# Two projection chunks of a hybrid encoder layer moved ahead of the state-space weight blocks, in loading, splitting and multiplying

### What is the reference?

```python
h = rms_norm(x, norm_g[0]) * (1.0 + scale) + shift
z = h @ w_in_even[0]
q, k, v, g_a, u, g_s = jnp.split(z, EVEN_SPLITS, axis=-1)
o_a = attn(rope(q), rope(k), v, sinks)             # softmax over own chunk and two before
bu = einsum('gpc,btgc->btgp', bbar, u)             # complex, 32 groups x 64 states
h_re, h_im = scan(abar, bu)                        # h[t] = abar * h[t-1] + bu[t]
y = gelu(einsum('gcp,btgp->btgc', c, h) + d * u)   # real part
a, gl = split(y @ w_glu + b_glu)
mixed = concat([o_a * silu(g_a), a * sigmoid(gl) * silu(g_s)])
x = x + gate * (mixed @ w_out_even[0])
```

### Which lines change?

`gs2` and `gs3` are loaded right after `gs1` and its `ada` pair, ahead of the eight `intra` and `cout` loads; the `ada` pair that stood between `gs2` and `gs3` now follows those eight. `gs2` is multiplied right after `gs1`, ahead of `outputs()`; `gs3` is multiplied at tile 1 of the loop in the place of `gs2`, and nothing at tile 2. ScalarE rounds `gs2` ahead of the tanh of `gs0` and `gs3` ahead of the tanh of `gs2`. GpSimd splits `gs2` ahead of its half of the states, and `gs3` after it, where it stood.

```diff
-AFTER_DENSE = ("q3", "ga0", "ga2", "ga3", "gs0", "gs1", "gs2", "gs3", "gs3", "out0_2", ...
+AFTER_DENSE = ("q3", "ga0", "ga2", "ga3", "gs0", "gs1", "gs3", "gs3", "gs3", "out0_2", ...
@@ loads()
     for name in DENSE:
-        if name == "gs2":
-            seq += [(x, i) for i in range(4) for x in ("intra", "cout")]
         if name == "out0_0":
             seq += [("glu", i) for i in range(4)]
         seq.append(("dense", INDEX[name]))
+        if name == "gs3":
+            seq += [(x, i) for i in range(4) for x in ("intra", "cout")]
@@ order(), which bank of PSUM each result takes
-    uses += scores(0) + [("gs0", ("gate", 5)), ("gs1", ("gate", 6))] + [(f"y{a}", ("gelu", a + 1)) for a in range(8)]
+    uses += scores(0) + [("gs0", ("gate", 5)), ("gs1", ("gate", 6)), ("gs2", ("gate", 7))] + [(f"y{a}", ("gelu", a + 1)) for a in range(8)]
     for t in range(4):
-        if t in (1, 2):
-            uses.append((f"gs{t + 1}", ("gate", 6 + t)))
+        if t == 1:
+            uses.append(("gs3", ("gate", 8)))
@@ TensorE
             project("gs1")
+            project("gs2")
             outputs()
             for t in range(4):
-                if t in (1, 2):
-                    project(f"gs{t + 1}")
+                if t == 1:
+                    project("gs3")
                 turn_probs(t)
@@ ScalarE
             round_to("gs1", 0)
             exps(0)
+            round_to("gs2", 0)
             gate_tanh("gs0", 4)
             gate_tanh("gs1", 5)
+            round_to("gs3", 0)
+            gate_tanh("gs2", 6)
             gelus()
             for t in range(4):
-                if t in (1, 2):
-                    round_to(f"gs{t + 1}", 1 if t == 1 else 0)
-                    gate_tanh(f"gs{t + 1}", 5 + t)
+                if t == 1:
+                    gate_tanh("gs3", 7)
@@ GpSimd
             split_to("ga2", 0)
             add_turned(3)
-            split_to("gs1", 0)
+            split_to("gs2", 0)
             (imaginary half of the states, last states)
             split_to("gs3", 0)
@@ VectorE
             gate("gs1", 5)
+            gate("gs2", 6)
             for t in range(4):
                 normalise(t)
-                if t in (1, 2):
-                    gate(f"gs{t + 1}", 5 + t)
+                if t == 1:
+                    gate("gs3", 7)
```

More of the change, by code:

```diff
@@ L73 @@
 ADA = [(0, 1), (0, 0), (0, 2), (1, 1), (1, 0), (1, 2)]
-AFTER_DENSE = ("q3", "ga0", "ga2", "ga3", "gs0", "gs1", "gs2", "gs3", "gs3", "out0_2", "out0_4", "out0_6", "c0", "c1", "c2", "c3")
+AFTER_DENSE = ("q3", "ga0", "ga2", "ga3", "gs0", "gs1", "gs3", "gs3", "gs3", "out0_2", "out0_4", "out0_6", "c0", "c1", "c2", "c3")
 def loads():
```

### What did one profiled run look like?

One profiled execution on the slowest core, in us unless ns is written; L12 is line 12 of the kernel. 1 busy time (PEld: TensorE's weight loads), 2 busy tenths in 40 slices (PEclk: granted clock), 3 DMA queues, 4 the chain that ended last, 5 costly groups with the idle time before them and its releaser, 6 DMA issues.

```text
span 584.2 us, 8925 instructions; the slowest of 8 cores (574.8 to 584.2 us)
## 1 busy us (share of the span) xinstructions
PE 484.6 (83%) x3481; PEld 400.0 (68%) x3483; DVE 350.3 (60%) x643; ACT 211.8 (36%) x394; POOL 276.3 (47%) x184
## 2 busy tenths in 40 slices
PE   2499858799789869988896969789969599999793
PEld 0176635578668647877655837578849499999793
DVE  6599899952584794496168055544237235544923
ACT  2352340653122535421331354334425425334330
POOL 4143341523537265686405030024764768788771
PEclk9999979597979969977857999679979799999997
DMA  7994844777951175424322716126861857545402
GB/s 228 296 314 125 235 57 112 206 148 137 237 144 38 54 202 185 149 108 146 144 96 85 219 70 216 62 84 214 288 256 36 270 182 255 183 158 177 126 1 75
DMA packets 39502, 92.29 MB, mean 158 GB/s; under 512 B 11220, under 2 KB 18164, under 8 KB 39316
## 3 DMA queue, kind: packets, MB, share of 16 engines
q1 hardware_dynamic: 31200, 81.06, 43.3%
q10 hardware_dynamic: 8260, 10.66, 8.1%
HBM read 81.57 MB, written 5.88 MB: 150 GB/s over the span
## 4 chain that ended last, share of the span: by engine, by line
PE 54%; DVE 20%; POOL 7%; DMA 6%; issue 6%; ACT 3%; SPq 1%; ACTq 1%; POOLq 0%; DVEq 0%
PE banks L516 12%; PE banks L517 11%; PE banks L518 11%; POOL pair L1354 3%; DMA raw<-in_ada 3%; PE banks L613 3%; PE banks L878 3%; DVE hl L1747 3%; PE banks L747 2%; PE banks L500 2%; DMA u_rows<-in_cols 2%; PE banks L585 2%; DVE ssm L1690 2%; DVE ts L1740 2%; PE banks L715 2%
## 5 line engine op out<-in xcount | busy, mean ns | idle before, releaser
L1354 POOL TENSOR_TENSOR pair<-raw,pair 128x1024 fp32r<-128x1024 f32 x66 | 159.7, 2439 | 131.6 <-ACT pair L927 131.6
L516 PE MATMUL banks<-hh,pair 128*128 128x264 f32 (+2 forms) x496 | 150.7, 304 | 17.4 <-POOL pair L1354 7.3
L517 PE MATMUL banks<-hl,pair 128*128 128x264 f32 (+2 forms) x496 | 147.0, 296 | 0.0
L518 PE MATMUL banks<-hh,pair 128*128 128x264 f32 (+2 forms) x496 | 146.5, 295 | 0.0
L516 PEld LDWEIGHTS banks<-hh,pair 128*128 128x128 f32 x496 | 97.6, 197 | 34.1 <-POOL pair L1354 12.9
L518 PEld LDWEIGHTS banks<-hh,pair 128*128 128x128 f32 x496 | 97.7, 197 | 0.8
L517 PEld LDWEIGHTS banks<-hl,pair 128*128 128x128 f32 x496 | 97.6, 197 | 0.6
L927 ACT ACTIVATE pair<-raw 128x1024 fp32r<-128x1024 f32 x66 | 67.8, 1053 | 34.2 <-DMA raw<-in_dense 28.6
L500 PE MATMUL banks<-raw,vecs 128*2 128x512 f32 x192 | 31.7, 740 | 24.6 <-DMA raw<-in_ada 24.5
L516 PE MATMUL banks<-pair,hh 128*128 128x512 f32 (+1 forms) x80 | 32.8, 410 | 0.0
L517 PE MATMUL banks<-pair,hh 128*128 128x512 f32 (+1 forms) x80 | 31.9, 399 | 0.0
(11 more groups left out here) (265 smaller groups left out, 943.3 us busy)
## 6 DMA issues: line engine op xcount, KB each, us to landing
raw<-in_dense SPq DMA_DIRECT2D x66, 512.0 KB, 4.4
raw<-in_ada SPq DMA_DIRECT2D x48, 512.0 KB, 5.8
u_rows<-frames_mem ACTq DMA_DIRECT2D x16, 256.0 KB, 5.0
raw<-ssm_scratch SPq DMA_DIRECT2D x8, 512.0 KB, 4.7
raw<-in_cols SPq DMA_DIRECT2D x5, 512.0 KB, 9.5
u_rows<-in_cols SPq DMA_DIRECT2D x4, 512.0 KB, 12.5
late<-in_fold SPq DMA_DIRECT2D x4, 512.0 KB, 10.1
late<-in_cols SPq DMA_DIRECT2D x4, 512.0 KB, 7.4
```

The lines of the kernel that those rows point to most:

```text
L516: pe.matmul(o, ah, bh, start=first_, stop=False)
L517: pe.matmul(o, ah, bl, start=False, stop=False)
L518: return pe.matmul(o, al, bh, start=False, stop=last_)
L1354: pool.tensor_tensor(lo, slot(("dense", n)), hi.bitcast(F32), ALU.subtract)\
```

### How long did it take before?

| what | value |
|---|---|
| median of 3 runs | 591.15 us (590.45 to 592.13) |
| profiled execution, its own time | 585.96 us, span of its slowest core (core 4) 584.2 us |
| spans of the 8 cores | 574.8 to 584.2 us |
| busy: PE, DVE, POOL, ACT | 83%, 60%, 47%, 36% |
| one rounding of a chunk, ACT L927 | 1053 ns |
| one split of a chunk, POOL L1354 | 2439 ns |
| one load of a dense chunk, from issue to landing | 4.4 us |
| stretch 300.0 to 315.4 us (`gs0`, `gs1`, scan, states) | PE busy 10.03, DVE 15.13, POOL 8.53 us, clock 0.83 |
| stretch 315.4 to 334.0 us (`outputs`) | PE busy 17.22, POOL 0.00 us, clock 0.84 |
| stretch 344.2 to 353.6 us (waiting for and multiplying `gs2`) | PE busy 4.33, POOL 5.65 us, clock 0.82 |
| stretch 353.6 to 381.4 us (rest of attention, turns) | PE busy 22.79 us, clock 0.78 |

### Did it help?

Run time went down by 0.74%.

The changed kernel takes 586.44 us (median of 8 runs, 583.53 to 589.09) against 589.98 us of the kernel before (median of 8 runs, 586.79 to 592.80). The ratio is 0.9926, 95% interval 0.9896 to 0.9955: 0.74% faster, or 4.4 us (2.7 to 6.1), while the two medians differ by 3.5 us. The predicted time was 586.2 us.

The account below looks back on a forecast made before the run. Two TensorE waits were taken to set the time: 5.44 us for the SSM states before `outputs()`, 5.11 us for the `gs2` split at tile 1. Terms -6.5 - 2.0 + 3.3 + 0.3 = -4.9 us gave 586.2 us, range 582.8 to 590.2.

Parts of the forecast that it names:

- Tile 1: At query tile 1, TensorE multiplies the already split `gs3` without waiting, so the turns start 6.5 us earlier.
- States later: Before the outputs, GpSimd's half of the states starts 3.5 us late behind the split of `gs2`: 3.3 us lost.
- A wait stays ahead of the outputs and their clock is low: Before the outputs, `gs2` matmuls fit into TensorE's wait at no cost; some 4 us of wait and a low clock stay.
- Tile 2: At query tile 2, the 3.1 us of `gs3` leave, but the turns then wait for the softmax: about 2 us kept.
- Third pair of blocks: In the outputs, the third Toeplitz block waits for the split of `gs3`: 0 to 1 us lost, 0.3 in the sum.

### Why was the prediction right, and where one step missed?

The main cause is the wait for the split at query tile 1. Before, `gs2` was rounded by ScalarE only behind the exponentials of tile 1, so TensorE stood 5.11 us and then multiplied in 4.3 us what takes 3.1 at the full clock. With `gs3` split long before, the turns of tile 1 follow those of tile 0 by 13.1 instead of 20.3 us (mean of eight cores). With `gs3` loaded behind the Toeplitz and C blocks but rounded early the kernel took 584.13 us; the same kernel with `gs3` rounded at tile 1, which puts one wait of 3.9 us back, took 590.18 us, no less than the kernel before (ratio 1.0015, 0.9987 to 1.0044). Without the early split nothing of the gain is left. The kernel with all splits early and both products left where they were keeps it (585.38 us, ratio 0.9902, 0.9870 to 0.9935).

- **Tile 1, said to gain 6.5 us: right.** 6.4 us on the core it was read from, 7.2 in the mean. It was read as the end of the preceding `ada` pair plus 2.9 us of product against 353.6 us, with the softmax ready at the same time as the product. So it came: the product took 3.1 us, the softmax was done 0.15 us before the turns started, and they followed the product directly.
- **States later, said to lose 3.3 us: right.** 3.1 in the mean, 3.6 on core 4. The split of `gs2` stands ahead of GpSimd's half of the states in its program; it was put at 0.9 us after the scan with 2.5 to 2.9 us to run, and ran from 1.1 us after the scan for 2.65 on core 4. On three cores it began 0.1 to 0.4 us before the scan ended, and there only 2.1 us were lost. With a split of 8 columns the outputs start 9.6 instead of 12.2 us after the scan, and the kernel takes 582.91 us. The remaining 0.6 us is `gs2` landing late on some cores.
- **A wait stays ahead of the outputs and their clock is low: right.** The wait is 5.7 us on core 4, where about 4 had been said (4.5 to 5.7 over the cores), and behind it a pair of products starts every 0.43 us instead of every 0.22. On all eight cores the outputs ran 3.4 to 5.7 us at this rate, against 3.8 to 6.0 before. That `gs2` is multiplied there saves nothing in the time: with both products back in the loop the kernel took 585.38 us, and the intervals of the two ratios overlap.
- **Tile 2, said to keep 2.0 of 3.1 us: wrong.** The arrival was right: the turns of tile 2 follow those of tile 1 by 8.0 instead of 10.1 us. But the step took for granted that what is gained there is carried on, and behind it 1.7 us were given back: 14.2 instead of 12.5 us to the turns of `y`. On every core TensorE now waits twice for the softmax of tile 2 (1.07 and 0.72 us), its clock falls (on core 4 the granted clock was 0.71 from 350.3 to 357.8 us and 1.00 over the same work before), and scores, attention and the turn of the conditioning rows take 2.69, 1.31 and 1.87 us on core 4 instead of 2.11, 0.91 and 1.05. VectorE takes the turned rows before its softmax of tile 3 and stands 1.63 us for them. In the mean of the eight cores the second wait costs 0.9 us, and the scores take 0.6, attention 0.3 and the turn 0.3 us more (before, the turn already took 1.5 to 1.9 us on six of them), while the waits for the softmax of tile 3 are 0.5 us shorter. With the product back at tile 2 the lengths on core 4 were 2.11, 0.91 and 1.25 us, and the stretch took 12.5 us in the mean. So 0.5 us were kept and not 2.0.
- **Third pair of blocks, whose load now waits for the split of `gs3`, said to cost 0 to 1 us and 0.3 in the sum: the wait was right, its cost was nothing.** That Toeplitz block was issued 2.2 us after the outputs started and landed 6.0 to 7.5 us after, ahead of its use at 9 to 10 us. The outputs did take 0.9 us longer (19.0 against 18.1) and their stalls 0.7 us, but TensorE stood for the C block behind it, which was issued as early as before and took up to 6.3 us to land, where it had been 5.1 at most; on two cores the clock fell behind that stall. With `gs3` loaded behind the blocks this was much the same (stalls 0.2 us shorter in the mean). Why the landing varies is open.

The sum of the terms was -4.9 us; the stages give +3.1 + 0.9 - 7.2 - 0.5 = -3.7 us, the times -4.4 us (2.7 to 6.1). Misses stand against each other: tile 1 gained 0.7 us more than said, tile 2 kept 1.5 us less, and the outputs took 0.6 us more. That the time came out within 0.2 us of the predicted 586.2 is therefore partly luck, the more so as the gain was taken off 591.15 us, a median of 3 runs, and the median over 8 runs is 589.98.

### What carries over to other kernels?

When an operand is prepared by a chain of engines, each with a fixed program, look at where in those programs it stands: here 5 us of TensorE's time hung on one rounding behind eight exponentials, and moving it was worth more than moving the product. What is moved forward also stands ahead of something: check which engine has the least slack at the new place. Here the split ahead of the states took back 2.5 us, and waiting for its chunk another 0.6; to round early and split `gs2` only behind the states was not run. Time saved at a stage that then waits for another engine is counted only as far as the next stage takes it over, and a wait that appears there can lower TensorE's clock and eat it.

### What did the runs show of the hardware?

VectorE and GpSimd held each other up here, and the one that started second paid. The clearest pair of rows is VectorE's second normalisation of the probabilities at tile 1 (128x1024) and GpSimd's split of a chunk. In the kernel before, core 4, VectorE starts first, at 345.79 us, and takes 1.22 us; GpSimd starts at 345.88, and its two splits take 5.65 us, where two alone take 4.7:

```profile
345.88 5.65 POOL L1354 TENSOR_TENSOR pair<-raw,pair 128x1024 fp32r<-128x1024 f32 x2 [30.52 <-ACT pair L927]
```

With the wait put back at tile 1 and one chunk split there, core 4, GpSimd starts 0.18 us ahead of VectorE. Its split takes 2.34 us, and the same normalisation takes 3.24 us; the third row is the first normalisation, with GpSimd idle:

```profile
342.14 2.34 POOL L1357 TENSOR_TENSOR pair<-raw,pair 128x1024 fp32r<-128x1024 f32 x1 [29.86 <-ACT pair L928]
...
342.32 3.24 DVE L1804 TENSOR_TENSOR frames_mem<-frames_mem,st 128x1024 f32<-128x1024 f32 x1
...
340.78 1.23 DVE L1804 TENSOR_TENSOR frames_mem<-frames_mem,st 128x1024 f32<-128x1024 f32 x1
```

The second one's end is in both cases about the sum of both behind the start of the first (345.79 + 1.22 + 2.34 = 349.35, where TensorE was released at 349.27; 342.14 + 2.34 + 1.23 = 345.71, where it ended at 345.56): they ran one after the other. The Trainium skill, GPSIMD Engine Reference, section Specifications, says that GpSimd's SBUF interfaces are shared with VectorE and that instructions of VectorE with two SBUF inputs contend for them. The trace agrees: all of these have two inputs in SBUF. In the changed kernel the same shows at the states on core 4, where VectorE's four operations of the real half take 7.41 us beside the split and GpSimd's first multiplications, and took 5.27 us before. So the early split held up VectorE's half too: it was done 9.4 instead of 8.6 us after the scan. The outputs were held by GpSimd's, done 12.6 us after the scan instead of 9.0.

```profile
300.79 7.41 DVE L1715 TENSOR_TENSOR late<-ssm 64x528 f32<-64x528 f32 x4
```

TensorE's clock. Behind the waits of 5.4 us (before) and 5.7 us (after) ahead of the outputs, core 4 was granted 0.50, the lower level of 1.2 GHz, for 6.0 and 3.8 us. On two cores of the changed kernel that had waited only 4.5 us the first products still ran at the full rate, and the clock fell 0.5 us later. Inside the outputs it fell behind stalls of 2.2 and 2.9 us on two cores and not behind one of 2.8 us on a third. Behind the waits of 1.07 and 0.72 us at tile 2 the stretch from the turns to the turn of the conditioning rows was longer on every core, but by different amounts (5.6 us in the mean, 4.8 to 7.0, against 3.7 to 3.8 before, 0.9 us of it the second wait itself): the scores took 2.65 to 3.88 us on five cores and 2.11 us as before on the other three. So what a short wait costs in clock differs between cores of one execution, and a stage that follows one is compared over all cores.
